# The first gate block of a feed-forward in seven products, and two key/value projections in 256-column operands

## The edit

`g0` joins the blocks in seven products. Its first product waits for the normed features one by one, and the transposes of the convolution's state come behind that product, ahead of the second. ScalarE takes the partial results of `g0`, and VectorE adds to them between the convolutions of the first two chunks. `kv1` and `kv2` are multiplied one behind the other, each over all four token tiles with a 256-column moving operand; the query's norms, which stood between the two halves of the tiles, now stand between `kv1` and `kv2`.

```diff
-COPIED = [f"mb{i}" for i in range(4)] + [f"{kind}{i}" for i in range(1, FFN // WCOLS) for kind in "ug"]
+COPIED = [f"mb{i}" for i in range(4)] + ["g0"] + [f"{kind}{i}" for i in range(1, FFN // WCOLS) for kind in "ug"]
...
-            def seven_products(name, ..., between=None, ready=None, middle=None):
+            def seven_products(name, ..., between=None, ready=None, middle=None, turn=None):
...
                 half_product(x, quarter(s, kc, 0, 0), top, kc, True, True, ready).then_inc(*S.inc(pe, "part"))
+                if turn:
+                    turn()
                 pe.wait_ge(*S.claim(pe, pool, second))
...
-                wide_few("kv12b", ("kv1", "kv2"))
-                wide_tiles("kv12l", ("kv1", "kv2"), (0, 1))
+                s = wload("kv1")
+                few("kv1b", s, 256)
+                tm("kv1a", s, 0, 256, 256, range(4))
                 pe.wait_ge(*S.at(pe, "consts", 0))
                 for r in range(R):
                     pe.wait_ge(*S.at(pe, "sq_q", r + 1))
                     product("S", f"qn{r}", lambda k: mean_h[:, :], lambda k: sq[r], 1)
-                wide_tiles("kv12h", ("kv1", "kv2"), (2, 3))
+                s = wload("kv2")
+                few("kv2b", s, 256)
+                tm("kv2a", s, 0, 256, 256, range(4))
...
-                for i in range(FFN // WCOLS):
-                    if i:
-                        h_seven(f"u{i}", "T", f"u{2 * i}", f"u{2 * i + 1}")
-                        h_seven(f"g{i}", "S", f"g{2 * i}", f"g{2 * i + 1}")
-                        continue
-                    raw_products(("u0", "u1"), wload("u0"), "n2", (0, 6), 0, 1)
-                    s = wload("g0")
-                    fm("S", "g0", s, 0, ready=("h_ready", KC))
+                def turn_conv():
+
                     pe.wait_ge(*S.at(pe, "conv_in"))
                     for q in range(3):
                         lo, hi = 8 * q, min(8 * q + 8, FC)
                         pe.wait_ge(*S.claim(pe, "T", f"ct{q}"))
...
-                    fm("S", "g1", s, P)
+                raw_products(("u0", "u1"), wload("u0"), "n2", (0, 6), 0, 1)
+                h_seven("g0", "S", "g0", "g1", lambda k: S.at(pe, "h_ready", KC + 1 + k), turn_conv)
+                for i in range(1, FFN // WCOLS):
+                    h_seven(f"u{i}", "T", f"u{2 * i}", f"u{2 * i + 1}")
+                    h_seven(f"g{i}", "S", f"g{2 * i}", f"g{2 * i + 1}")
...
-                wide_key("kv12l", 0)
+                value_key(1)
                 for r in range(R):
                     query_root(r)
-                wide_key("kv12h", 2)
+                value_key(2)
...
-                for c in range(2):
-                    gelu(c)
+                take("g0", 0, "g0", aT[:, 0, 0:HALF])
+                take("g0", 1, "g1", aT[:, 1, HALF:NT])
+                gelu(0)
+                take("g0", 2, "g0", aT[:, 0, HALF:NT])
+                take_last("g0", aT[:, 1, 0:HALF])
+                gelu(1)
...
-                for c in range(2):
-                    conv(c)
-                for c in range(2):
-                    dv.wait_ge(*S.at(dv, "gelu", c + 1))
-                    dv.wait_ge(*S.filled(dv, f"g{c}"))
-                    b = S.banks(dv, f"g{c}")
-                    tt(two(aT[:, c, :]), pair2(b), two(acc[c % 2]), ALU.mult).then_inc(*S.drain(dv, f"g{c}"))
-                    dv.wait_ge(*S.drained(dv, f"g{c}"))
-                    dv.nop().then_inc(*S.inc(dv, "aT"))
+                conv(0)
+                add_seven("g0", "g0", "g1", aT[:, 0, :], aT[:, 1, :])
+                conv(1)
+                gated(0)
                 for i in range(1, FFN // WCOLS):
                     c = 2 * i
-                    if i > 1:
-                        gated(c - 1)
+                    gated(c - 1)
```

More of the change, by code:

```diff
@@ L243, in last_ticket @@
     if name[:2] == "kv":
-        return "kv0a" if name == "kv0" else "kv12h"
+        return name + "a"
     if name[:2] in ("pa", "pb"):
@@ L251, in last_ticket @@
     kind, i = name.rstrip("0123456789"), int(name.lstrip("abcdefghijklmnopqrstuvwxyz"))
-    if kind in "ug" and i:
+    if kind in "ug" and name != "u0":
         return f"{kind}{2 * i}"
@@ L982, in few @@
                 mm.then_inc(*S.fill(pe, ticket))
[L984 to L1009, removed]
             def raw_products(tickets, slot, norm, mean_at, raw0, total):
@@ L1034, in half_product, with seven_products @@
                 return mm
-            def seven_products(name, pool, first, second, kc, top, low, right, t1, t2, t3, t4, taken, between=None, ready=None, middle=None):
+            def seven_products(name, pool, first, second, kc, top, low, right, t1, t2, t3, t4, taken, between=None, ready=None, middle=None, turn=None):
                 n, s = SEVEN_AT[name], wload(name)
@@ L1110, in out_seven, with h_seven @@
                                ready=None if i else lambda k: S.at(pe, "mix", 2 * k + 1))
-            def h_seven(name, pool, first, second):
+            def h_seven(name, pool, first, second, ready_h=None, turn=None):
                 n = COPIED_AT[name]
@@ L1118, in h_seven @@
                                (ready[0], lambda k: hsum[:, 0, k, :]), (ready[1], lambda k: hsum[:, 1, k, :]),
-                               (ready[2], lambda k: hsum[:, 2, k, :]), (ready[3], lambda k: hsum[:, 3, k, :]), taken)
+                               (ready[2], lambda k: hsum[:, 2, k, :]), (ready[3], lambda k: hsum[:, 3, k, :]), taken, ready=ready_h, turn=turn)
             def down_seven(n, between):
@@ L1153, in _ @@
                 b = S.banks(pe, "kvf")
-                pe.wait_ge(*S.drained(pe, "kv12b"))
+                for j in (1, 2):
+                    pe.wait_ge(*S.drained(pe, f"kv{j}b"))
                 pe.matmul(PS[0:NS, b, :], fold4[:, :], kvs[:, 1:3, :].rearrange("p j n -> p (j n)"), start=True, stop=True).then_inc(*S.fill(pe, "kvf"))
@@ L1776, in query_root, with value_key @@
                     run(two(sq[r]), pair2(b), ACT.Sqrt, bias=eps_c).then_inc(*S.drain(act, f"qn{r}"))
[L1778 to L1792, removed]
+                def value_key(j):
+                    act.wait_ge(*S.filled(act, f"kv{j}b"))
+                    b = S.banks(act, f"kv{j}b")
+                    run(kvs[:, j, :], PS[:, b, 0:256], ACT.Copy).then_inc(*S.drain(act, f"kv{j}b"))
+                    act.wait_ge(*S.filled(act, f"kv{j}a"))
+                    b = S.banks(act, f"kv{j}a")
+                    run(kv[:, 0:4, j, :], PS[:, b:b + 2, :].rearrange("p a (t n) -> p (a t) n", t=2), ACT.Copy).then_inc(*S.drain(act, f"kv{j}a"))
                 for r in range(2):
@@ L1811, in _ @@
                 run(skv, skv, ACT.Sqrt, bias=eps_c, scale=1.0 / HD).then_inc(*S.inc(act, "k_root"))
-                value_key()
+                value_key(0)
                 act.wait_ge(*S.filled(act, "kvf0"))
@@ L2258, in _ @@
                     query_scale(r)
-                for j in "lh":
-                    dv.wait_ge(*S.drained(dv, f"kv12{j}"))
+                for j in (1, 2):
+                    dv.wait_ge(*S.drained(dv, f"kv{j}a"))
                 dv.wait_ge(*S.drained(dv, "kvf"))
```

## The computation

```python
h = rmsnorm(x, g_attn)
(q_a, kv_cmp, kv_slc, kv_win, ...) = jnp.split(h @ w_in, SPLIT_IDX, axis=-1)   # each kv part: 256 columns
...
h2 = rmsnorm(x, g_ffn)
u, gt = jnp.split(h2 @ w_up, 2, axis=-1)                    # 2 x 2816 columns
u_ext = jnp.concatenate([conv_buf.astype(u.dtype), u], axis=1)
acc = b_conv
for k in range(CONV_W):                                     # 3 taps
    acc = acc + w_conv[k] * u_ext[:, k:k + T]
x = x + (jax.nn.gelu(acc) * gt) @ w_down
```

## Baseline

| what | value |
|---|---|
| time, median of 3 runs | 2132.64 us (2127.68 to 2135.15) |
| time of the profiled execution | 2147.14 us |
| span of the profiled execution | 2145.4 us |
| TensorE (matmul) busy | 2105.4 us (98%) |
| VectorE busy | 1150.5 us (54%) |
| GpSimd busy | 675.6 us (31%) |
| ScalarE busy | 516.2 us (24%) |
| chain that ended last, TensorE's share | 94% |

### Profiler output for the unedited kernel

The page is one execution under the profiler, slowest core; times in us unless marked ns, Lnnn a source line. Parts: engine busy times, 40 slices in busy tenths (PEclk is TensorE's granted clock), DMA queues, the critical chain, the costliest instruction groups (busy, mean ns, idle before and its releaser), DMA issues.

```text
span 2145.4 us, 30202 instructions
## 1 busy us (share of the span) xinstructions
PE 2105.4 (98%) x11751; PEld 1660.1 (77%) x11751; DVE 1150.5 (54%) x2384; ACT 516.2 (24%) x1112; POOL 675.6 (31%) x789
## 2 busy tenths in 40 slices
PE   8999999999999999999989999999999999999999
PEld 6587866678888888888856877666788888888887
DVE  5466757754436555453325666577463454555522
ACT  3124124532122222210111231254221222222000
POOL 5140044203222444443330400531232234444332
PEclk9999999999999999999999999999999999999999
DMA  6774631113222222222282746211132222222222
GB/s 164 237 244 163 262 123 59 40 43 104 76 89 72 79 89 89 81 79 74 68 293 77 265 177 243 94 49 30 60 103 82 79 79 79 79 93 87 79 69 75
DMA packets 172304, 237.52 MB, mean 111 GB/s; under 512 B 39551, under 2 KB 151680, under 8 KB 169408
## 3 DMA queue, kind: packets, MB, share of 16 engines
q1 hardware_dynamic: 153320, 133.11, 20.5%
q0 software_dynamic: 18400, 102.36, 12.9%
q10 hardware_dynamic: 444, 0.12, 0.0%
HBM read 222.76 MB, written 21.11 MB: 114 GB/s over the span
## 4 chain that ended last, share of the span: by engine, by line
PE 94%; DVE 2%; ACT 1%; DMA 1%; issue 1%; another core or an unknown queue 1%; POOL 0%; SPq 0%; DVEq 0%; ACTq 0%; POOLq 0%
PE PS L1033 53%; PE PS L949 11%; PE PS L1187 6%; PE PS L971 3%; PE PS L1024 3%; PE PS L1523 3%; PE PS L1440 2%; PE PS L460 2%; PE PS L1451 2%; PE PS L1008 2%; ACT arena L1734 1%; PE PS L1398 1%; DMA arena<-in_cache_kv_slc_dram,idx 1%; PE PS L1423 1%
## 5 line engine op out<-in xcount | busy, mean ns | idle before, releaser
L1033 PE MATMUL PS<-arena,ring 128*128 128x272 f32 x1632 | 401.3, 393 | 0.9 <-DVE xT L2115 0.6
L1033 PEld LDWEIGHTS PS<-arena,ring 128*128 128x128 f32 x1632 | 309.3, 190 | 66.0 <-issue 2.4
L1734 ACT ACTIVATE arena<-PS 128x272 f32<-128x272 f32 (+12 forms) x442 | 175.8, 423 | 737.7 <-PE PS L1033 286.1
L2115 DVE TENSOR_TENSOR arena<-PS,arena 128x272 f32<-128x272 f32 (+4 forms) x298 | 138.8, 476 | 368.2 <-PE PS L1033 273.6
L1033 PE MATMUL PS<-hT,ring 128*128 128x272 f32 x1120 | 279.2, 394 | 1.7 <-ACT arena L1734 1.2
L1033 PEld LDWEIGHTS PS<-hT,ring 128*128 128x128 f32 x1120 | 211.4, 190 | 47.5 <-issue 4.0
L2115 DVE TENSOR_TENSOR xT<-PS,xT 128x272 f32<-128x272 f32 x224 | 98.9, 441 | 252.2 <-PE PS L1033 252.0
L860 POOL TENSOR_TENSOR qT<-ring 128x512 f32<-128x512 f32 (+1 forms) x38 | 48.8, 1285 | 383.6 <-PE PS L1033 255.5
L2121 DVE SCALAR_TENSOR_TENSOR arena<-arena,prm 128x32 f32<-128x32 f32 (+1 forms) x176 | 144.1, 819 | 22.1 <-ACT arena L1734 18.2
L949 PE MATMUL PS<-hT,ring 128*128 128x272 f32 x640 | 151.6, 394 | 4.0 <-issue 1.8
L1033 PE MATMUL PS<-arena,kv_kT 128*128 128x272 f32 x616 | 149.7, 392 | 0.0
(11 more groups left out here) (366 smaller groups left out, 3051.3 us busy)
## 6 DMA issues: line engine op xcount, KB each, us to landing
ring<-in_w_up_dram SPq DMA_DIRECT2D x88, 512.0 KB
ring<-in_w_in_dram SPq DMA_DIRECT2D x68, 512.0 KB
ring<-in_w_down_dram SPq DMA_DIRECT2D x32, 512.0 KB
arena<-in_state_kv_win_dram POOLq DMA_DIRECT2D x4, 2048.0 KB
ring<-in_w_out_dram SPq DMA_DIRECT2D x16, 512.0 KB
out_dram<-in_state_kv_win_dram POOLq DMA_DIRECT2D x2, 4064.0 KB, 39.5
ring<-in_w_down_dram SPq DMA_DIRECT2D x16, 384.0 KB
ring<-in_w_in_dram SPq DMA_DIRECT2D x16, 256.0 KB
```

The costliest lines, as they stand in the source:

```text
L1033: mm = pe.matmul(PS[:, bank, 0:HALF], weight[:, k, :], rhs(k), start=(start and k == 0), stop=(stop and k == kc - 1), skip_group_check=not ...
L1734: return nc.scalar.activation(out, in_, func, **kw)
L2115: return nc.vector.tensor_tensor(out, a, b_, op)
```

## Forecast, written ahead of the run

TensorE was taken to bound both places (busy 98% of the span, 94% of the chain of waits). About +7 us in the feed-forward and -7 us at the keys and values sum to near zero: 2133 us, between 2127 and 2141.

## Measured

New time over old: 1.0048, so close to no change.

| | before | after |
|---|---|---|
| time, median of 6 runs | 2132.43 us (2127.68 to 2135.15) | 2142.41 us (2140.51 to 2144.08) |
| ratio to before, 95% interval | | 1.0048 (1.0038 to 1.0057) |
| time of the profiled execution | 2147.14 us | 2142.80 us |
| span of the profiled execution | 2145.4 us | 2141.1 us |

The change costs about 10 us. The two profiled executions say the opposite: there the kernel before takes 4 us longer. The one of the kernel before was 14.7 us above that kernel's median, the one of after lies at its median. So the totals of these two profiles can't be set against each other, only stretches that look alike otherwise.

A forecast was written before the change was run, and what follows sets the result against it.

The forecast's parts named there:

- about +7 us in the feed-forward: Gate block, two layers: six products end 2.2 us later per layer, plus 1.4 us for a slow start.
- about -7 us at the keys and values: Keys and values: second layer's 6.2 us wait and 1.4 us slow start go, against +0.4 us a layer.
- The stall in the feed-forward: Gate block: TensorE stands from about 659.6 until 663.6; third transpose group needs PSUM VectorE reads behind four activation sums.
- One product of eight saved: Gate block: seven products instead of eight save a quarter of the 7.50 us row, about 1.9 us.
- A slow start of 1.4 us: Gate block, behind the stall: TensorE starts slowly after idling, as 16 instructions took 3.35 against 1.92 us; 1.4 us added.
- Nothing behind the gate block: Feed-forward, the block after the gate block: the prediction entered no extra cost there.
- The narrow operand costs nothing to speak of: Keys and values: 64 instructions of 256 columns take 14.08 us, 32 of 512 14.00 us; +0.4 us a layer with doubled small products.
- A wait of 6.2 us and a slow start of 1.4 us removed in the second layer: Keys and values: idling before the first wide product, taken as second weight block's load, goes with that block needed 15 us later.
- The rival: Second layer's keys and values: idling isn't the second block's load, only the feed-forward stall remains; about 2140 us; slower 0.27.

## Looking back

### Why the prediction missed: one step real, one read from an untypical execution

The prediction was no change, 2133 us between 2127 and 2141: about +7 us in the feed-forward, set off by about -7 us at the keys and values. The change measured 2142.41 us against 2132.43 us, a ratio of 1.0048 (1.0038 to 1.0057). The loss in the feed-forward came as forecast, somewhat larger; the gain that was to set it off did not.

**The main cause of the +10 us** is that TensorE stops for 4.00 us in each layer, between the second and third group of the state's transposes, and starts again at half clock. The change puts the transposes behind the first product of the gate block. Their third group needs the PSUM place of the first, and VectorE empties that place only behind its four activation sums, at 658.04 in the first layer, while TensorE stands from 654.47 to 658.47. The granted clock drops to half meanwhile, and the 16 matmuls behind take 5.38 us from start to start instead of 3.67 us. With only VectorE's three copies moved ahead of three of the four sums the wait fell to 0.27 us, the clock stayed whole, the 16 matmuls took 3.81 us, and the kernel took 2133.52 us, ratio 1.0011 (1.0000 to 1.0021). With the gate block's part of the change alone the kernel took 2144.84 us, ratio 1.0062 (1.0045 to 1.0078); with the keys' and values' part alone 2130.78 us, ratio 1.0003 (0.9993 to 1.0013).

Point by point:

- *The stall in the feed-forward, forecast as standing from 659.6 to 663.6, 4.0 us.* Right in place, cause and length: 4.00 us in either layer.
- *One product of eight saved, about 1.9 us a layer.* Right as TensorE's work (a product is 1.83 us), but not as a gain. With the long wait removed the gate block took 16.78 us against 16.45 us before, since the fifth product then waited 1.57 us for a copy that ScalarE made only behind a gelu. With that copy put ahead of the gelu as well the block took 14.94 us, and the kernel 2129.45 us, ratio 0.9993 (0.9983 to 1.0003).
- *A slow start of 1.4 us: the first products behind the stall take longer.* Right in kind, too small: 1.7 us more in the 16 matmuls and about 0.3 us in the six transposes, both at half clock.
- *Nothing behind the gate block.* Missed: the next block takes 13.24 us instead of 12.83 us. Its third product waits for ScalarE's copy of the first partial result, which ends at 675.82, behind the second gelu (674.88); and that gelu now comes late, since VectorE's second convolution stands behind its sums for the gate block. The gate block's 4.06 us (stop, slow start and the product saved, together) and these 0.41 us make 4.47 us a layer, 9.0 us in the two, where about 7 were forecast.
- *The narrow operand costs nothing to speak of, about +0.4 us a layer.* Nearly: 65.89 us instead of 65.12 us for the stretch of the first layer, +0.77 us, in part a new wait of 0.32 us for a PSUM place.
- *A wait of 6.2 us and a slow start of 1.4 us removed in the second layer.* This is the step that failed. The kernel before was read in a profiled execution of 2147.14 us, 14.7 us above the median of its runs, and the wait was taken from there at its full length. Profiled again at 2132.7 us, the same kernel waits 2.75 us in that place with no slow start, and a second wait of 4.12 us in the first layer is not there at all; with the gate block's part of the change alone the wait in that place is 2.02 us, with a slow start of 1.7 us. The two executions of the kernel before differ by 13.9 us in just the stretches of the queries, keys and values. The mechanism was right, as far as the profiles with landing times show it: in the second profile of the kernel before, the product that needs both weight blocks starts at 1101.68, and the second block lands at 1101.62. With the change the first block's product starts at 1104.67, ahead of that block's landing at 1106.62, and doesn't wait. For the 6.22 us of the first profile, which has no landing times, the same cause is inferred. But the wait removed is worth 2.05 us net of the dearer products, and the first layer gives 0.77 us of that back: about -1.3 us where -7 was forecast. The keys' and values' part alone bears this out: its interval reaches from -1.5 to +2.8 us.
- *The rival: about 2140 us, if the wait is not for the second block.* The measured 2142.41 us lies close to that figure, but that is luck: the wait is for the second block in both profiles of that product that have landing times, so the rival's condition isn't met; the wait was only shorter than the sum had it.

In the two profiled executions that lie near their kernels' medians (2132.7 us before, 2142.80 us after) the sum is +9.0 us in the feed-forward and about -1.3 us at the keys and values, 7.7 us; +10.0 us (8.1 to 12.2) was measured. The rest of the difference between these two executions lies where the change edits nothing. In the token mixers the granted clock falls to half for a few microseconds in some executions (0.50 from 475 to 480 us in the profile after). From a group of 64 small matmuls to the norm behind it the profile after takes 27.13 us instead of 23.83 us in the first layer and 27.12 us instead of 25.52 us in the second, 4.9 us more. The first layer's last queries, on the other hand, start 2.05 us earlier. Together that makes 10.5 us, where the spans are 10.1 us apart. The lower clock in the first layer's stretch comes and goes in one and the same kernel: 0.84 of full speed from 480 to 500 us in one of the two profiles of the kernel before, none in the other. Whether the change makes it more frequent was not tried.

The Trainium skill says on the page "TensorE: Matmul & The Clock Gate", Part 1, that the array's clock has two states and that "the default state is throttled, and activity releases the throttle". The trace agrees: 0.50 of full speed from 657 to 661 us behind the stop, 1.00 from 663 us. The same part says that the number of slow matmuls varies between runs of one kernel. The rows here vary likewise, between the layers of one execution and between two kernels alike in this stretch: the same 16 matmuls behind a wait of 4.0 us took 5.54 and 5.57 us in the two layers of the change, and 6.97 and 6.29 us with the gate block's part alone.

### What to carry to other kernels

Before a wait in a profile is entered into a sum, set that execution's own time beside the median of the runs: an excess of the size of the waits that a change is to remove says that they may not be the kernel's. When a reordering puts small work of TensorE earlier, follow the PSUM places that it needs to the engine that empties them, and that engine's order: 0.3 us of copying behind 5 us of sums stopped the array for 4 us. And where one wait covers another, the saving shows only when both are gone, so follow the partial results of the shortened products through the other engines' order as well.

### What the runs showed of the hardware

A stop of TensorE of 4.0 us cost a further 2.0 us and more at half clock (0.50 from 657 to 661 us). A stop of 1.57 us in the same block, with the clock read as 1.00 in every 2 us window around it, cost 1.84 us in all (16.78 us against 14.94 us). The length of a stop alone did not decide: ahead of the product of the second layer that needs two weight blocks, with the same instructions before and behind it, a stop of 2.75 us in one execution left the clock at 1.00 (1.92 us for the 16 matmuls), and a stop of 2.02 us in another, with the gate block's part of the change, was followed by 0.50 from 1111 to 1113 us (3.59 us).

Two executions of one program differed by 13.9 us in the stretches of the queries, keys and values, in waits of TensorE and the slow starts behind them. The DMA engines were busy there all the time: 370 to 382 GB/s from 50 to 70 us, 380 to 434 GB/s from 1085 to 1115 us of the slower execution.

The table load ahead of the gelu took 1.28 us in the run with the copies moved. The Trainium skill, page "ScalarE: Activation LUTs", section "What ACT_TABLE_LOAD costs", puts it at about 1283 ns; the trace agrees.
